# First-layer expert weights in two loads of 4 MB instead of four of 2 MB

## The diff under test

The first layer's weights come in two loads of four slots (4 MB each, 32 KB per partition in one piece, `s=4`); the second layer keeps its two loads of 2 MB. Slots are ordered anew: chunks 0 to 3 lie in slots 8 to 11, chunks 4 to 7 in slots 4 to 7, the second layer in slots 0 to 3. A first-layer load is waited for ahead of chunks 0 and 4, and its slots are released after chunks 3 and 7. The rows lie four to a partition, and the transposes of the gathered tokens read every fourth column.

```diff
+LOADS = [(0, 4), (4, 4), (8, 2), (10, 2)]
...
-        hn_cols = [hn[:, 256 * (j // 2) + j % 2:256 * (j // 2) + 256:2] for j in range(4)]
+        hn_cols = [hn[:, j:512:4] for j in range(4)]
...
         def slot_of(c):
 
-            return (HALF + c) % SLOTS
+            return 4 * (2 - c // 4) + c % 4
...
             def load_expert(e, wait_free):
 
-                for c in range(0, SLOTS, 2):
+                for c, n in LOADS:
                     wait_free(c)
-                    dst = ring[:, slot_of(c):slot_of(c) + 2, :].rearrange("p s n -> p (s n)")
+                    dst = ring[:, slot_of(c):slot_of(c) + n, :].rearrange("p s n -> p (s n)")
                     if c < KD:
-                        rows = w1[0, ds(e, 1), c * P:(c + 2) * P, :].rearrange("a (p s) n -> p (a s n)", s=2)
+                        rows = w1[0, ds(e, 1), c * P:(c + 4) * P, :].rearrange("a (p s) n -> p (a s n)", s=4)
...
-                elif c >= HALF:
-                    for slot in (slot_of(c), slot_of(c) + 1):
-                        sp.wait_ge(*release(max(m for m in range(len(STREAM)) if m % HALF == slot)))
+                else:
+                    for slot in range(slot_of(c), slot_of(c) + dict(LOADS)[c]):
+                        if slot < HALF:
+                            sp.wait_ge(*release(max(m for m in range(len(STREAM)) if m % HALF == slot)))
...
-                    for pair in range(SLOTS // 2):
-                        sp.wait_ge(w_used[pair], i)
-                        sp.sem_inc(w_loaded[pair], 16)
+                    for c, n in LOADS:
+                        sp.wait_ge(w_used[c // 2], i)
+                        sp.sem_inc(w_loaded[c // 2], 16)
...
                 for k in range(KD):
-                    if k % 2 == 0:
+                    if k % 4 == 0:
                         pe.wait_ge(w_loaded[k // 2], 16 * i + 16)
...
-                    if k % 2:
-                        mm.then_inc(w_used[k // 2], 1)
+                    if k % 4 == 3:
+                        mm.then_inc(w_used[k // 2 - 1], 1)
...
-                v.wait_ge(w_used[KD // 2 - 1], i + 1)
+                v.wait_ge(w_used[KD // 2 - 2], i + 1)
```

## What the kernel has to compute

```python
D_MODEL = D_FF = 1024; N_EXPERTS = 32; TOP_K = 4        # 256 tokens, all float32
logits = hf @ w_router + b_router
top_val, top_idx = lax.top_k(logits, TOP_K)
gate = jax.nn.softmax(top_val, axis=-1)
...                                                     # tokens sorted by expert
def expert_block(args):
    xblk, e = args
    u = xblk @ w1[e] + b1[e]                            # w1[e]: 1024 x 2048, 8 MB
    return swiglu_clamped(u) @ w2[e] + b2[e]            # w2[e]: 1024 x 1024, 4 MB
...
out = jnp.zeros((n_tok + 1, d)).at[slot_tok].add(ys * slot_w[:, None])
```

## Baseline

| | |
|---|---|
| median of 3 runs | 1276.45 us (1275.43 to 1277.65) |
| profiled execution | 1277.25 us, span 1275.4 us |
| PE (TensorE matmul) | 1186.8 us, 93% of the span |
| DVE (VectorE) / ACT (ScalarE) | 469.7 us, 37% / 211.1 us, 17% |
| queue of SyncE's loads (q1) | 460.24 MB, 87.9% of 16 DMA engines' span |
| chain that ended last | PE 61%, DMA 35%, of which `ring<-in_w` 34% |
| first layer's matmuls, L833 | 482.0 us, x2176, mean 596 ns |
| second layer's matmuls, L914 | 242.7 us, x1088, mean 599 ns |
| loads of expert weights | x192, 2048 KB each, 20.9 us from issue to landing |

### Its profile

One profiled execution on the slowest core, in us unless ns is written; L12 is line 12 of the kernel. 1 busy time (PEld: TensorE's weight loads), 2 busy tenths in 40 slices (PEclk: granted clock), 3 DMA queues, 4 the chain that ended last, 5 costly groups with the idle time before them and its releaser, 6 DMA issues.

```text
span 1275.4 us, 15077 instructions
## 1 busy us (share of the span) xinstructions
PE 1186.8 (93%) x5763; PEld 547.4 (43%) x5763; DVE 469.7 (37%) x907; ACT 211.1 (17%) x344; POOL 46.8 (4%) x32
## 2 busy tenths in 40 slices
PE   5999999998999998989999999989999999999986
PEld 2888899854333333323333333333333333333331
DVE  0574765345243322222342322333232223333223
ACT  1313421112111111111111111111111111111102
POOL 0001731000000000000000000000000000000000
PEclk9999999999999999999999999999999999999998
DMA  9944557777999999999959999999996999999994
GB/s 356 305 132 145 218 205 278 223 264 276 393 430 428 429 430 428 429 428 429 429 224 426 428 430 429 428 428 429 428 429 278 394 429 429 430 430 428 428 429 190
DMA packets 63687, 465.28 MB, mean 365 GB/s; under 512 B 7505, under 2 KB 32178, under 8 KB 36018
## 3 DMA queue, kind: packets, MB, share of 16 engines
q1 hardware_dynamic: 58448, 460.24, 87.9%
q10 hardware_dynamic: 5090, 4.49, 1.6%
q0 software_dynamic: 128, 0.26, 0.1%
HBM read 462.09 MB, written 1.05 MB: 363 GB/s over the span
## 4 chain that ended last, share of the span: by engine, by line
PE 61%; DMA 35%; ACT 2%; DVE 1%; issue 1%; ACTq 1%; SPq 0%; DVEq 0%
DMA ring<-in_w 34%; PE bank L833 23%; PE bank L509 11%; PE bank L914 10%; PE bank L531 3%; PE bank L884 2%; PE bank L797 2%; PE bank L699 2%; PE bank L730 2%; PE bank L804 2%; DMA ring<-in_w_ada 1%; ACT gatesT L1685 1%; PE bank L488 1%; PE bank L922 0%; PE bank L529 0%
## 5 line engine op out<-in xcount | busy, mean ns | idle before, releaser
L833 PE MATMUL bank<-ring,gatesT 128*64 128x512 f32 x2176 | 482.0, 596 | 28.9 <-DMA ring<-in_w 28.0
L833 PEld LDWEIGHTS bank<-ring,gatesT 128*64 128x64 f32 x2176 | 150.7, 137 | 333.4 <-issue 273.6
L914 PE MATMUL bank<-ring,gatesT 128*64 128x512 f32 x1088 | 242.7, 599 | 29.8 <-ACT gatesT L1685 29.8
L1388 DVE TENSOR_TENSOR ybT<-bank,modreg 128x512 f32<-128x512 f32 x68 | 43.8, 686 | 459.5 <-PE bank L833 459.5
L914 PEld LDWEIGHTS bank<-ring,gatesT 128*64 128x64 f32 x1088 | 78.1, 137 | 170.9 <-issue 170.9
L509 PE MATMUL bank<-hT,ring 128*128 128x256 f32 x640 | 140.9, 380 | 0.0
L509 PEld LDWEIGHTS bank<-hT,ring 128*128 128x128 f32 x640 | 120.6, 190 | 16.8 <-issue 1.3
L1680 ACT ACTIVATE gatesT<-gatesT 128x512 f32<-128x512 f32 x34 | 21.5, 631 | 508.5 <-DVE gatesT L1392 508.5
L1404 DVE TENSOR_TENSOR gatesT<-bank,area 128x512 f32<-128x512 f32 x34 | 23.5, 692 | 179.6 <-PE bank L914 179.6
L1378 DVE TENSOR_TENSOR x_sb<-x_sb,bank 128x512 f32<-128x512 f32 x136 | 84.3, 682 | 3.1
L884 PE MATMUL bank<-gatesT 64*128 64x512 f32 x280 | 69.6, 615 | 0.6 <-ACT gatesT L1690 0.6
(11 more groups left out here) (287 smaller groups left out, 725.3 us busy)
## 6 DMA issues: line engine op xcount, KB each, us to landing
ring<-in_w SPq DMA_DIRECT2D x192, 2048.0 KB, 20.9
ring<-in_w_ada SPq DMA_DIRECT2D x24, 1024.0 KB, 8.8
ring<-in_w_in SPq DMA_DIRECT2D x20, 1024.0 KB, 5.4
ring<-in_w_out SPq DMA_DIRECT2D x4, 1024.0 KB, 12.8
ring<-in_w_branch_gdn SPq DMA_DIRECT2D x4, 512.0 KB, 5.8
ring<-in_w_branch_lru SPq DMA_DIRECT2D x4, 512.0 KB, 7.1
area<-modreg ACTq DMA_DIRECT2D x28, 64.0 KB, 6.3
x_sb<-in_x SPq DMA_DIRECT2D x2, 512.0 KB, 4.7
```

The lines of the kernel that those rows point to most:

```text
L833: mm = pe.matmul(bank[bU[half]][64 * group:64 * group + 64, :], hsel[:, k % 4, C64 * (k // 4):C64 * (k // 4) + C64], w[:, at:at + 512], st ...
L914: mm = pe.matmul(bank[bY][64 * group:64 * group + 64, :], actT[:, k % 4, 64 * (k // 4):64 * (k // 4) + 64], w[:, kk, 512 * group:512 * gro ...
L1388: ins = v.tensor_tensor(yb_flat[:, 512 * half:512 * half + 512], bank[bU[half]][:, :], bias_now[:, half, :], ALU.add)
```

## On the chip

The kernel now needs 1.2% more time.

The changed kernel takes 1293.0 us (1290.83 to 1293.49), the kernel before beside it 1276.35 us: a ratio of 1.0124 (95% interval 1.0111 to 1.0136), 16.6 us slower. The profiled execution took 1293.49 us, its span is 1291.6 us.

A forecast was written before the change was run, and what follows sets the result against it. The stream of expert weights was taken to bound the kernel: plus 20 us at the ends and restarts of stretches, minus 9 us from a faster rate, net plus 10.5 us, giving 1287 us with a range of 1280 to 1297.

The forecast's parts named there:

- The direction: Whole kernel: slower, net plus 10.5 us, with chances of 0.84 for slower, 0.06 for within 0.2% and 0.10 for faster.
- both mechanisms: Expert weight loads of twice the size cost at both ends of a stretch: more matmuls after the last, later first load.
- the gain: First-layer loads, some 607 us over 31 experts: 32 KB pieces move 1.5% faster than 16 KB ones, minus 9 us.
- the ends: Ends of three stretches: 32 matmuls instead of 16 follow the last first-layer load, about 3.4 us more each, 10.3 us.
- the starts: Restarts: first load 3.5 us later at two repeated items, 7 us; second expert, partly hidden by a gap, about 2.5 us.
- The transposes that read every fourth column: Strided transposes in the same chain: nothing counted, since they read every fourth column already for the activations.
- no release came too late for the queue: Middle of a stretch: nothing changes, since every release still comes before the queue needs it.

## Looking back

### Why the kernel became slower, and where the prediction stood

**The main cause.** A load is also the unit in which PE waits for weights and in which their slots come free again. The time of 1276.35 us grew to 1293.0 because, with two first-layer loads of 4 MB instead of four of 2 MB, twice as much matmul work stands behind the last load of each run of experts, and the next run's first load leaves twice as late. The weights' transfers bound three stretches of the kernel; each ends at an item that repeats its expert and loads nothing, or at the end of the kernel, and each must be entered and left. At the three ends the matmuls behind the last load took 8.78, 7.09 and 7.11 us instead of 3.65, 3.65 and 3.68: 12.0 us more. At the three starts the first load left 8.59, 7.21 and 7.21 us into a first layer instead of 3.99, 3.77 and 3.77: 11.5 us more. Against these 23.5 us the stretches themselves were 8.9 us shorter: 4.8 from the longer pieces, 3.5 because gaps in the queue behind the first start closed (the late release alone shows them), 0.6 not assigned. With the late wait alone put into the kernel before (2 MB loads, but PE waits for both loads of a half layer at once), the last matmuls took 15.4 us more and the kernel 1293.32 us. With the late release alone (2 MB loads, issued only when all four slots of a half layer are used) it took 1285.62 us. The kernel before took 1277.63 us beside both. The two together, in 4 MB loads of unchanged 16 KB pieces, took 1300.35 us.

**The direction and both mechanisms were right.** The prediction was slower, 1287 us in a range of 1280 to 1297, from 20 us lost at ends and starts and 9 us won by the rate. Measured were +16.6 us. Of the 6 us between, the gain was 4.2 us too large, the ends cost 1.7 us more, the starts 1.5 us less, and 1.6 us are scatter between executions; what is left is rounding and the part not assigned. In part the errors cancel by luck, the starts against the ends.

**The gain from longer pieces was mis-sized.** The forecast took a first-layer rate 1.5% higher, 9 us, worked out from 411 GB/s with 8 KB pieces at the start of the kernel and 428 with 16 KB. Two kernels that differ in the piece, 16 or 32 KB, and otherwise only in the stride of the transposes, whose time did not change, show what it is worth: the longer piece shortened the three stretches from 890.07 to 885.24 us: 4.8 us, and the period of an expert from 29.36 to 29.23 us on average. That is 0.7% of the 19.6 us of first-layer loads in it. The 411 GB/s were not the rate of the piece size alone: in that window (18 to 21 us) 174 packets of a second queue moved 0.01 of the 1.23 MB and took 3.7% of the DMA engines' time, about the 4% by which the two rates differ. The Trainium skill, "DMA: Bandwidth & Descriptors", section "Where 436 GB/s comes from", puts a ceiling of 435 GB/s on the 16 ports into on-chip memory. The trace agrees: 12.58 MB in 29.37 us are 428 GB/s, in 29.23 us 430, so little was left to win. The same section gives about 358 GB/s as the limit for loads from the chip's main memory; there the measurement decides, and it is 428.

**The ends were sized for the full clock.** The forecast was 3.4 us at each of three ends, 10.3 us; measured were 12.0, because at one of them the 32 matmuls took 8.78 us instead of 7.1. One wait of 2.0 us stands where two of 0.67 and 1.24 us stood, and behind such a wait the granted clock can fall to half, 1.2 GHz. It did so in the changed kernel for 9 of the 12 half layers (chunks 4 to 7) behind idle pieces of 2.0 us; in the middle of a stretch it costs nothing, because PE then only waits less for the next load. With the late wait alone all three ends met it, which is why that kernel is as slow as the full change. Two matmul calls of 0.9 us together, added to that kernel inside the idle piece, so that 1.3 us of it remained, left none of 14 half layers at half clock, and the three ends at 7.09, 7.09 and 7.10 us.

**The starts were sized nearly right.** Forecast were 7 us for a later first load at the two repeated items and 2.5 us net for the second expert, where a gap in the queue would hide a part. Measured were 3.44 us twice, 6.9, and at the second expert 4.6 us, of which the late release alone gave 3.5 back in the stretch, since the queue of the kernel before had gaps there (295 and 238 GB/s in two windows of 2 us within 25 us of the start): 1.1 us net. Stretches 2 and 3 gave nothing back.

**What the forecast had no term for.** The expert part of the profiled execution started 1.64 us later. It does not belong to the change: the kernel was already 1.84 us behind at 62 us, at a run of matmuls that started at 60.17 us before and at 62.01 after, and the first load of expert weights left only at 265.44 and 267.91 us. Four kernels whose code up to there is that of before started the expert part 0.2 to 1.2 us later than it. So it is put down to scatter between executions.

**What cost nothing, as forecast.** The transposes that read every fourth column take 1.17 or 1.18 us per item as before, and in the middle of a stretch no release came too late for the queue.

### What to carry to other kernels

Where transfers bound a loop, the size of a load hardly matters in the middle of it and matters at every place where the stream starts or stops: count these places, and charge each with the work behind the last load and the delay of the first release. A larger load pays only if its rate gain over the whole stream is more than that; read the rate from a stretch that carries the same kind of load alone. Merging two short waits into one long one can also halve TensorE's clock behind it, which counts only where PE, not the load, ends next.

### What the runs showed of the hardware

- Granted clock behind an idle piece. In the changed kernel PE stood still for 2.0 us ahead of the half layer at 516.01. Windows of it (from and to, length, busy us of PE, PEld, DVE, ACT and POOL, granted clock, DMA share, GB/s):

```profile
514.00:516.00 2.00, 0.01 (x2) 0.00 (x0) 0.00 (x0) 0.00 (x0) 0.00 (x0) 1.00 0.98 418
516.00:518.00 2.00, 1.99 (x8) 0.73 (x10) 0.00 (x0) 0.00 (x0) 0.00 (x0) 0.81 1.04 442
518.00:520.00 2.00, 2.00 (x6) 0.49 (x4) 0.00 (x0) 0.00 (x0) 0.00 (x0) 0.50 1.00 426
520.00:522.00 2.00, 2.00 (x10) 0.68 (x8) 0.00 (x0) 0.00 (x0) 0.00 (x0) 0.84 0.98 418
522.00:525.00 3.00, 3.00 (x16) 1.01 (x14) 0.16 (x1) 0.00 (x0) 0.00 (x0) 1.00 1.02 437
```

  It fell after the matmuls had begun again, to 0.50, which is 1.2 GHz, and came back within the same half layer; the loss is 1.7 us each time (8.78 us against 7.09). The same idle piece does not always do it: with the late wait alone, 2.17 us was followed by 8.73 us of matmuls and 2.13 us by 7.09. The Trainium skill, "TensorE: Matmul & The Clock Gate", section "What's actually happening", says that the monitor's window runs freely and is not tied to the kernel's start. By that rule, equal gaps with unequal outcomes are to be expected; the traces fit it and do not prove it.
- Length or sum of the idle time. In an expert's first layer the kernel before stood still for 0.67 and 1.24 us, the changed one for 2.00 us at once (last column: idle before, releaser):

```profile
627.01 3.65 PE L833 MATMUL bank<-ring,gatesT 128*64 128x512 f32 x16 [0.67 <-DMA ring<-in_w]
631.90 3.65 PE L833 MATMUL bank<-ring,gatesT 128*64 128x512 f32 x16 [1.24 <-DMA ring<-in_w]
```

```profile
632.93 8.78 PE L835 MATMUL bank<-ring,gatesT 128*64 128x512 f32 x32 [2.00 <-DMA ring<-in_w]
```

  Behind pieces of 0.5 to 1.2 us in the kernel before no 16 matmuls were slow (3.65 to 3.68 us). Behind pieces of 2.0 to 2.2 us in three kernels (the changed one, the one with 16 KB pieces, the one with the late wait alone) 25 of 40 half layers were. The 1.91 us in two pieces are nearly the 2.00 us in one, which speaks for the length of the single piece. But the four single pieces of 1.6 to 1.9 us in these traces were not followed by the half clock either, and the two added matmul calls shortened the piece and the sum alike, so which of the two decides is not shown.
- The half clock heals itself in a stretch bound by loads: after 8.81 us, PE reached the next wait 1.7 us later and stood there for 0.3 us instead of 2.0, and the next half layer took 7.1 us. Hence the pattern of every second expert, and the chance by which an end meets it.
- Two float32 matmul calls of 64 output rows ran side by side when they went to the two halves of a bank (0.9 us for two), and one after the other when both went to the same half (1.7 us).
